# Rotary frequencies, rotary norm gains and layer norm columns laid out by DMAs through a scratch row in memory

## The chip, the cores and the metric

One core of one Trainium2 chip runs the program. The metric is the device time of one execution in microseconds (us); the lower, the better. Weights, inputs and constants lie in the chip's memory when the time starts, and the output has to be back in it when it ends. TensorE is called PE here, VectorE DVE, ScalarE ACT, GpSimd POOL and SyncE SP, as in the profile.

## The reference, cut to what matters

Two layers of a mixer over 512 tokens of 1024 channels, in float32. Each layer projects `rms_norm(x)` by one wide matrix into four branches (a gated MLP A, a pooling branch B, a latent attention C, a stick-breaking attention D), adds them up under gates, and adds a gated embedding. The change touches three small things in it: the frequencies and the gains of the rotary part of branch C, and the layer norm's weight and bias in branch A.

```python
freqs = ROPE_THETA ** (-jnp.arange(half) / half)          # 32 numbers
ang = positions[:, :, None] * freqs                       # cos and sin of it turn q and k
q = rms_norm(q, qn_g); k = rms_norm(k, kn_g)              # 192 gains each, the last 64 of them rotary
v = layer_norm(v, ln_g, ln_b)                             # 512 weights, 512 biases
mixed = einsum('gts,bnsgc->bntgc', w, v) + b_s            # ln_g, ln_b are applied behind this product
```

## The kernel before, in words

Tokens or channels lie on 128 partitions. Every float32 product is made of three passes over operands that are split in a high and a low part (`mm3`, L491 to L493). Weights come as 116 chunks per layer, most of 512 KB, in the order that `chunk_order` writes out by hand. A chunk is loaded by SP into one of four slots (`load`, L397: SP waits there until PE is done with the chunk four places earlier), ACT copies its high part out (L972), POOL subtracts to get the low part (L464, L466), and PE multiplies. Every engine has its instructions in one fixed order, and they meet in semaphores only.

The change lies in `front`, the first part of a layer. Its chunks are lat0 to lat3 (the latents of branch C), av0 to av3 (the values of branch A, 24 matmuls each), bx3 to bx0 (branch B), bz0, and so on. What happens there besides, layer 0:

- SP, behind av0's loads: the frequencies as a column (`freq`, L416), four pieces of the positions (L418), and the whole table of constants (`c_st`, L420, 838 columns). Behind av1's loads, where `ROWS_BY` says: the layer norm's weights and biases as 8 rows of 128 (`ln_t`, L426) and a bias row spread over all partitions (`rows`, L428).
- DVE: `constants_taken` (L1355 to L1363) and `gain_rows` (L1398 to L1401), which puts the rotary gains on the diagonal of `gain_d`; `freq_b` (L1412). Then the norm's root per token, and the latents' variances, which ACT turns into roots (L1018); then the latents are scaled out of PSUM (L1428 to L1432).
- PE, in the middle of av1 (layer 0 only): a transpose of `freq_b` (L514) spreads the frequencies along the free axis of every partition. DVE copies 32 of them out of PSUM (`freq_row`, L1441) and makes the angles in `rope_angles` (L1368 to L1377).
- PE, between av2 and av3 (both layers), in `rope_rows`: a transpose of `ln_t` into columns (L575) and a product of `ones` with `gain_d` (L576), which spreads the gains over all partitions. DVE takes both out of PSUM (`ln_col`, L1456, and `gain_row`, L1457) at step 3 of the ladder below.
- DVE takes the reciprocal of the root row `r_b` (L1444) and then climbs a ladder of eight steps, one per tile of x: `n_t` (L1449, x times gain times 1/root), ACT copies its high part (`h_hi`, L1025), and DVE subtracts for the low part (`h_lo`, L1332). PE's bx3 needs one tile of `h_lo` every three matmuls. Between `h_hi` 3 and 4 ACT also converts chunk bx2, and POOL follows with bx2's low part.

The readers of the three things come later: `mix_off` (L1565) reads `ln_col` and `rows`, and `rope_tables` behind it multiplies cosines and sines by `gain_row`.

Of the kernel before, what the change touches and what calls it, by code (L numbers as in the profile page):

```python
# [7 lines left out]
F32 = mybir.dt.float32  # L8
# [7 lines left out]
P = 128  # L16
# [53 lines left out]
ROWS_BY = "av2"  # L70
# [29 lines left out]
FREQ_AT = 2 * 512  # L100
# [24 lines left out]
def build(nc, x_in, p_in, pos_in, w_in, par_in, rows_in, const_in, out):  # L125
    ctx = ExitStack()
    with ctx:
# [21 lines left out]
        gain_row = sb("gain_row", [P, 2, 2, HALF])  # L149
# [5 lines left out]
        gain_d = sb("gain_d", [P, 2 * ROPE])  # L155

# [11 lines left out]
        def plan(start, stop, *items):  # L168
# [22 lines left out]
        vn_hi, vn_lo, rows, mix_off, ln_t = plan(  # L191
            36, 58, ("vn_hi", [TB, SEQ], F32R), ("vn_lo", [TB, SEQ], F32R), ("rows", [SEQ], F32),
            ("mix_off", [G, P], F32), ("ln_t", [P], F32))
# [9 lines left out]
        pos_i, pos_f, freq = plan(22, 23, ("pos_i", [TB], I32), ("pos_f", [TB], F32), ("freq", [G + 1], F32))  # L203
        ang, turns, freq_b = plan(22.5, 24, ("ang", [TB, HALF], F32), ("turns", [TB, HALF], F32), ("freq_b", [P], F32))
        (freq_row,) = plan(21.5, 22, ("freq_row", [HALF], F32))
# [50 lines left out]
        def sems(names):  # L256
            return [sem(n) for n in names.split()]

        x_loaded = [sem(f"x_loaded{d}") for d in range(KD)]
        pos_loaded, par_loaded, const_loaded, rows_loaded, p_loaded, out_stored = sems(  # L260
            "pos_loaded par_loaded const_loaded rows_loaded p_loaded out_stored")
# [6 lines left out]
        ones_made, consts_made, rope_args, rope_sines, freq_made, freq_ready, freq_taken = sems(  # L268
            "ones_made consts_made rope_args rope_sines freq_made freq_ready freq_taken")
        hx_hi_made, hx_made, n_squared, n_summed, n_split, n_total, n_root = sems(  # L270
            "hx_hi_made hx_made n_squared n_summed n_split n_total n_root")
        gain_diag, gain_ready, gain_taken, h_scaled, h_hi_made, h_made = sems(
            "gain_diag gain_ready gain_taken h_scaled h_hi_made h_made")
# [116 lines left out]
        def _(sync):  # L390
# [25 lines left out]
            sync.dma_start(freq[:], const_in[:, CC["inv_win"].start:CONSTS]).then_inc(pos_loaded, 16)  # L416
# [65 lines left out]
        def _(pe):  # L482
# [20 lines left out]
            def project_rows(l, name, i, hi, lo, b, n=SEQ, rope_frequencies=False, taken=None):  # L503
# [64 lines left out]
            def rope_rows(l):  # L568
# [3 lines left out]
                if l == 0:  # L572
                    pe.wait_ge(freq_taken, after(0))
# [1391 lines left out]
```

## Time and profile before

| | |
|---|---|
| median of 3 runs | 1360.32 us (1359.97 to 1360.63) |
| the profiled execution | 1360.18 us |
| its span in the trace | 1358.4 us |
| PE busy | 1351.6 us, 99% of the span |
| granted PE clock | full in all 40 slices of the page |
| DVE, ACT, POOL busy | 702.0, 560.5, 607.3 us |
| moved by DMA | 126.32 MB |

The span runs from the first to the last recorded instruction; the execution's own time is 1.8 us longer. Matmuls are pipelined: one of 512 columns is shown with 0.39 us, but the next starts 0.23 us behind it, so what PE spends on a piece of work is read from the starts. "Idle before" in brackets is time in which the engine did nothing ahead of that instruction, with whoever ended it.

### The profile page before, as it was taken

How to read it: one execution, taken by the hardware profiler on the slowest of the kernel's cores; microseconds unless marked ns; L12 is line 12 of the kernel's file. 1: busy time of each engine (PE TensorE's matmuls, PEld its weight loads, DVE VectorE, ACT ScalarE, POOL GpSimd, SP SyncE). 2: the span in 40 equal slices, each digit the busy share in tenths (PEclk: the TensorE clock that was granted, in tenths of full speed). 3: DMA queues.
4: the chain of work that ended last, by engine and by line, in shares of the span. 5: the costliest groups of instructions: out<-in, count | busy, mean ns of one | idle time of the engine just before them, and what ended most of it. 6: DMA issues, size and time to landing. Idle time of an engine off the chain costs nothing.

```text
span 1358.4 us, 16146 instructions
## 1 busy us (share of the span) xinstructions
PE 1351.6 (99%) x6401; PEld 1137.2 (84%) x6401; DVE 702.0 (52%) x1065; ACT 560.5 (41%) x870; POOL 607.3 (45%) x455
## 2 busy tenths in 40 slices
PE   9999999999999999999999999999999999999998
PEld 8788888888888888888888888888888888888887
DVE  7996445145553223274779955451445432333743
ACT  6365454255552222224444554443555322222242
POOL 3444252444444445454565542334333444544543
PEclk9999999999999999999999999999999999999999
DMA  7222222223222333333333231223222233333332
GB/s 208 93 86 94 63 78 76 91 82 90 81 78 93 94 106 96 109 95 96 102 105 94 85 94 63 78 75 97 78 78 81 90 95 105 96 93 110 103 97 94
DMA packets 68268, 126.32 MB, mean 93 GB/s; under 512 B 9040, under 2 KB 37984, under 8 KB 68192
## 3 DMA queue, kind: packets, MB, share of 16 engines
q1 hardware_dynamic: 66960, 124.72, 30.0%
q8 instruction: 51, 0.84, 0.3%
q10 hardware_dynamic: 1232, 0.55, 0.1%
q14 instruction: 25, 0.20, 0.1%
HBM read 123.15 MB, written 2.10 MB: 92 GB/s over the span
## 4 chain that ended last, share of the span: by engine, by line
PE 97%; DVE 2%; ACT 1%; POOL 0%; issue 0%; DVEq 0%
PE ps L491 31%; PE ps L493 31%; PE ps L492 31%; PE ps L764 1%; PE ps L699 1%; PE ps L800 1%; PE ps L686 1%; PE ps L541 0%; PE ps L551 0%; PE ps L582 0%; DVE n_t L1449 0%; PE ps L556 0%; DVE h_lo L1332 0%; DVE r_b L1444 0%; ACT w_hi L972 0%; PE ps L618 0%
## 5 line engine op out<-in xcount | busy, mean ns | idle before, releaser
L464 POOL TENSOR_TENSOR w_lo<-w_raw,w_hi 128x512 fp32r<-128x512 f32 x222 | 305.6, 1377 | 724.7 <-ACT w_hi L972 724.6
L491 PE MATMUL ps<-h_hi,w_hi 128*128 128x512 f32 (+1 forms) x1160 | 453.0, 390 | 1.0 <-DVE h_lo L1332 1.0
L493 PE MATMUL ps<-h_hi,w_lo 128*128 128x512 f32 (+1 forms) x1160 | 450.5, 388 | 0.0
L492 PE MATMUL ps<-h_lo,w_hi 128*128 128x512 f32 (+1 forms) x1160 | 450.3, 388 | 0.0
L972 ACT ACTIVATE w_hi<-w_raw 128x1024 fp32r<-128x1024 f32 x227 | 238.6, 1054 | 174.2 <-PE ps L493 168.6
L466 POOL TENSOR_TENSOR w_lo<-w_raw,w_hi 128x512 fp32r<-128x512 f32 x222 | 303.8, 1369 | 0.0
L491 PEld LDWEIGHTS ps<-h_hi,w_hi 128*128 128x128 f32 x1160 | 217.9, 188 | 46.7 <-DVE h_lo L1332 2.6
L493 PEld LDWEIGHTS ps<-h_hi,w_lo 128*128 128x128 f32 x1160 | 217.9, 188 | 44.9
L492 PEld LDWEIGHTS ps<-h_lo,w_hi 128*128 128x128 f32 x1160 | 218.0, 188 | 43.3
L1767 DVE SCALAR_TENSOR_TENSOR m_part<-th,ps 128x512 f32<-128x512 f32 x48 | 33.0, 688 | 238.0 <-PE ps L493 237.9
L1197 ACT ACTIVATE th<-ps 128x512 f32<-128x512 f32 x48 | 28.7, 598 | 183.5 <-PE ps L493 183.5
L491 PE MATMUL ps<-act_hi,w_hi 128*128 128x512 f32 x192 | 75.3, 392 | 0.0
L493 PE MATMUL ps<-act_hi,w_lo 128*128 128x512 f32 x192 | 74.9, 390 | 0.0
L492 PE MATMUL ps<-act_lo,w_hi 128*128 128x512 f32 x192 | 74.8, 389 | 0.0
L492 PE MATMUL ps<-m_lo,w_hi 128*128 128x512 f32 x128 | 49.8, 389 | 0.0
L493 PE MATMUL ps<-m_hi,w_lo 128*128 128x512 f32 x128 | 49.8, 389 | 0.0
L491 PE MATMUL ps<-m_hi,w_hi 128*128 128x512 f32 x128 | 49.8, 389 | 0.0
L493 PEld LDWEIGHTS ps<-act_hi,w_lo 128*128 128x128 f32 x192 | 36.0, 188 | 7.6
L492 PEld LDWEIGHTS ps<-act_lo,w_hi 128*128 128x128 f32 x192 | 36.1, 188 | 7.3
L491 PEld LDWEIGHTS ps<-act_hi,w_hi 128*128 128x128 f32 x192 | 36.1, 188 | 7.3
L491 PE MATMUL ps<-w_hi,act_hi 128*128 128x512 f32 (+1 forms) x96 | 37.0, 386 | 0.4 <-POOL w_lo L466 0.4
L1592 DVE SCALAR_TENSOR_TENSOR merged<-th_b,ps 128x512 f32<-128x512 f32 x16 | 11.0, 685 | 50.9 <-PE ps L493 50.9
(329 smaller groups left out, 1997.1 us busy)
## 6 DMA issues: line engine op xcount, KB each, us to landing
w_raw<-w_in SPq DMA_DIRECT2D x180, 512.0 KB, 3.5
w_raw<-w_in SPq DMA_DIRECT2D x92, 128.0 KB, 2.4
w_raw<-w_in SPq DMA_DIRECT2D x36, 256.0 KB, 3.0
x<-x_in SPq DMA_DIRECT2D x8, 256.0 KB, 4.8
w_raw<-w_in SPq DMA_DIRECT2D x32, 64.0 KB, 2.2
out_x<-x SPq DMA_DIRECT2D x7, 256.0 KB, 3.9
p_raw<-p_in SPq DMA_DIRECT2D x2, 512.0 KB, 4.4
w_raw<-w_in ACTq DMA_DIRECT2D x4, 128.0 KB, 3.0
```

Source lines behind the costliest of these rows:

```text
L464: pool.tensor_tensor(w_lo_t[s][:, 0:4, :], w_raw_t[s][:, 0:4, :], w_hi_t[s][:, 0:4, :].bitcast(F32), ALU.subtract)
L466: pool.tensor_tensor(w_lo_t[s][:, 4:8, :], w_raw_t[s][:, 4:8, :], w_hi_t[s][:, 4:8, :].bitcast(F32), ALU.subtract).then_inc(w_lo_made, 1)
L491: pe.matmul(o, a_hi, b_hi, start=first, stop=False, skip_group_check=skip)
L492: pe.matmul(o, a_hi, b_lo, start=False, stop=False, skip_group_check=skip)
L493: return pe.matmul(o, a_lo, b_hi, start=False, stop=last, skip_group_check=skip)
L686: last = pe.matmul(ps[:, s:s + keys], q[at_, b * P:keys], k[at_, 0:keys], start=False, stop=q is qr_lo, skip_group_check=True)
L699: last = pe.transpose(ps[:, o:o + P], prob[:, i:i + P], ident[:])
L764: last = pe.transpose(ps[:, b * 512 + t * P:b * 512 + (t + 1) * P], i, ident[:])
L800: last = pe.transpose(ps[:, o:o + P], sp[:, i:i + P], ident[:])
L972: act.activation(w_hi_t[s][:, 0:n, :], w_raw_t[s][:, 0:n, :], ACT.Copy).then_inc(w_hi_made, 1)
L1197: act.activation(th[:, i % 4, :], bank(b), ACT.Tanh, scale=0.5).then_inc(g_tanh, 1)
L1767: dve.scalar_tensor_tensor(o, th[:, i % 4, :], 1.0, bank(b), ALU.add, ALU.mult).then_inc(y_taken, 1)
```

## The change

Nothing of the three is laid out by PE and DVE any more; DMAs do it.

- A scratch row of 288 numbers in memory (`table_row`) takes the 32 frequencies and the rotary gains of both layers (2 x 2 x 64), written by DMAs from memory to memory, one element of 4 bytes per descriptor (`store_row`). `load_table` makes SP wait until they are stored and loads the row into all partitions (`table`): the frequencies behind av1's loads, the gains behind bz0's.
- `ln_col` is loaded directly, transposed, by a DMA of 128 x 8 elements of 4 bytes. It and `rows` move from av2's place in SP's order to bx0's (`ROWS_BY`).
- Of the constants only the identity and the mask, keep and edge columns are read (128 and 193 of 838 columns), by two DMAs.
- Gone: the transposes and the product on PE (L514, L575, L576) with their waits, and on DVE `gain_d`, `freq_b`, `freq_row`, `ln_col` and `gain_row`.

```diff
-ROWS_BY = "av2"
+ROWS_BY = "bx0"
...
-FREQ_AT = 2 * 512
+FREQ_AT = 2 * DEPTH * ROPE
+TABLE = FREQ_AT + HALF
...
+        table_row = nc.dram_tensor("table_row", (TABLE,), F32).ap()
+
+        def gain_of(l, u):
+            o = (2 * l + u) * ROPE
+            return table[:, o:o + ROPE].rearrange("p (a c) -> p a c", a=2)
...
             load(0, "av0")
-            sync.dma_start(freq[:], const_in[:, CC["inv_win"].start:CONSTS]).then_inc(pos_loaded, 16)
+            def store_row(start, source):
+                n = source.shape[0]
+                sync.dma_start(table_row[start:start + n].rearrange("(p u) -> p u", u=1), source,
+                               allow_slow_non_contiguous=True).then_inc(row_stored, 16)
+
+            def load_table(start, stop, stored):
+                sync.wait_ge(row_stored, 16 * stored)
+                sync.dma_start(table[:, start:stop], table_row[start:stop].partition_broadcast(P)).then_inc(table_loaded, 16)
+
+            sync.dma_start(c_st[:, CC["ident"]], const_in[:, CC["ident"]]).then_inc(const_loaded, 16)
+            from_mask = slice(CC["mask_d"].start, CC["inv_win"].start)
+            sync.dma_start(c_st[:, from_mask], const_in[:, from_mask]).then_inc(const_loaded, 16)
+            store_row(FREQ_AT, const_in[0:HALF, CC["freq"]])
             for t in range(TB):
                 sync.dma_start(pos_i[:, t:t + 1], pos_in[t * P:(t + 1) * P].rearrange("(p u) -> p u", u=1)).then_inc(
                     pos_loaded, 16)
-            sync.dma_start(c_st[:], const_in).then_inc(const_loaded, 16)
             for l in range(DEPTH):
                 for name in ORDER:
                     if name == ROWS_BY:
                         if l:
                             sync.wait_ge(*end_of(l - 1, "wo7"))
-                        sync.dma_start(ln_t[0:2 * G, :], rows_in[l, 0:2].rearrange("u (g p) -> (u g) p", p=P)).then_inc(
-                            rows_loaded, 16)
+                        sync.dma_start(sm("ln_col"), rows_in[l, 0:2].rearrange("u (g p) -> p (u g)", p=P),
+                                       allow_slow_non_contiguous=True).then_inc(rows_loaded, 16)
...
                         load(l, name)
+                    if l == 0 and name == "av1":
+                        load_table(FREQ_AT, TABLE, 1)
+                    if l == 0 and name == "bx2":
+                        for k in range(DEPTH):
+                            for u, part in enumerate(("qr", "kr")):
+                                c = k * PARAMS + PC[part].start
+                                store_row((2 * k + u) * ROPE, par_in[0:ROPE, c:c + 1])
+                    if l == 0 and name == "bz0":
+                        load_table(0, FREQ_AT, 1 + 2 * DEPTH)
...
-                    if rope_frequencies and u:
-
-                        pe.wait_ge(freq_made, after(0))
-                        pe.wait_ge(lat_taken, after(0))
-                        pe.transpose(ps[:, FREQ_AT:FREQ_AT + P], freq_b[:], ident[:]).then_inc(freq_ready, 1)
...
-            def rope_rows(l):
-
-                pe.wait_ge(gain_diag, after(l))
-                pe.wait_ge(lat_taken, after(l))
-                if l == 0:
-                    pe.wait_ge(freq_taken, after(0))
-                pe.wait_ge(rows_loaded, (l + 1) * 32)
-                pe.transpose(ps[:, 2 * 512 + P:2 * 512 + P + 2 * G], ln_t[0:2 * G, :], ident[0:2 * G, 0:2 * G])
-                pe.matmul(bank(2, P), ones[:], gain_d[:], start=True, stop=True).then_inc(gain_ready, 1)
...
-                dve.wait_ge(const_loaded, 16)
+                dve.wait_ge(const_loaded, 32)
...
-            def gain_rows(l):
-
-                dve.tensor_scalar(gain_d[:, 0:ROPE], ident[:, 0:ROPE], col(l, "qr"), None, ALU.mult)
-                dve.tensor_scalar(gain_d[:, ROPE:P], ident[:, 0:ROPE], col(l, "kr"), None, ALU.mult).then_inc(
-                    gain_diag, 1)
+            def pool_gains(l):
+
...
-                    dve.wait_ge(pos_loaded, 16 * (TB + 1))
-                    dve.tensor_scalar(freq_b[:], ones[:], freq[:, G:G + 1], None, ALU.mult).then_inc(freq_made, 1)
...
                 if l == 0:
-                    dve.wait_ge(freq_ready, after(0))
-                    dve.tensor_copy(freq_row[:], ps[:, FREQ_AT:FREQ_AT + HALF]).then_inc(freq_taken, 1)
-                    dve.wait_ge(freq_taken, after(0))
+                    dve.wait_ge(pos_loaded, 16 * TB)
+                    dve.wait_ge(table_loaded, 16)
                     rope_angles()
...
-                    if k == 3:
-                        dve.wait_ge(gain_ready, after(l))
-                        dve.tensor_copy(sm("ln_col"), ps[:, 2 * 512 + P:2 * 512 + P + 2 * G])
-                        dve.tensor_copy(gain_row[:].rearrange("p q a c -> p (q a c)"), bank(2, P)).then_inc(
-                            gain_taken, 1)
...
                     if l == 0:
                         dve.wait_ge(rope_sines, after(0))
+                        dve.wait_ge(table_loaded, 32)
```

How the instructions move is shown at the two places of layer 0 that the prediction speaks of. First SP's queue from av0's last loads to av2's, before and then with the change (`w_raw_49` to `w_raw_51` are the slots of av0, av1 and av2; a shape is partitions x elements, and in brackets stands what the row waits for):

```order
L397 DMA w_raw_49<-w_in 128x2x128 x3
L416 DMA freq<-const_in 128x5
L418 DMA pos_i<-pos_in 128x1 x4
L420 DMA c_st<-const_in 128x838
L397 DMA w_raw_50<-w_in 128x2x128 [waits slot_done1]
L397 DMA w_raw_50<-w_in 128x2x128 x3
L426 DMA ln_t<-rows_in 8x128
L428 DMA rows<-rows_in 128x512
L397 DMA w_raw_51<-w_in 128x2x128 [waits slot_done2]
```

```order
L400 DMA w_raw_49<-w_in 128x2x128 x3
L430 DMA c_st<-const_in 128x128
L432 DMA c_st<-const_in 128x193
L422 DMA table_row<-const_in 32x1
L435 DMA pos_i<-pos_in 128x1 x4
L400 DMA w_raw_50<-w_in 128x2x128 [waits slot_done1]
L400 DMA w_raw_50<-w_in 128x2x128 x3
L428 DMA table<-table_row 128x32 [waits row_stored]
L400 DMA w_raw_51<-w_in 128x2x128 [waits slot_done2]
```

The store of the frequencies goes out three places behind av0, and the table's load, with a new wait, stands ahead of av2's loads, where the two row loads stood.

Second DVE from the sum of the rotary key's squares to the reciprocal of the root row, before and then with the change:

```order
L1437 TENSOR_REDUCE small<-n_t 128x4 [waits dve_step]
L1441 COPY freq_row<-ps 128x32 [waits freq_ready,dve_step]
L1368 CAST pos_f<-pos_i 128x4 [waits freq_taken]
L1370 TENSOR_TENSOR ang<-pos_f,freq_row 128x128 [waits dve_step]
L1371 TENSOR_SCALAR turns<-ang 128x128 [waits dve_step]
...
L1444 RECIPROCAL r_b<-r_b 128x512
```

```order
L1440 TENSOR_REDUCE small<-n_t 128x4 [waits dve_step]
L1376 CAST pos_f<-pos_i 128x4 [waits table_loaded,pos_loaded,dve_step]
L1378 TENSOR_TENSOR ang<-pos_f,table 128x128 [waits dve_step]
L1379 TENSOR_SCALAR turns<-ang 128x128 [waits dve_step]
L1380 TENSOR_SCALAR turns<-turns 128x128 [waits dve_step]
...
L1446 RECIPROCAL r_b<-r_b 128x512
```

The copy that waited for PE's transpose is gone; the cast of the positions waits for two DMAs in its place.

## Rows read from the trace of the kernel before

**Rows 1.** The page, part 4: shares of the chain that ended last, by engine.

```profile
PE 97%; DVE 2%; ACT 1%; POOL 0%; issue 0%; DVEq 0%
```

**Rows 2.** Windows of PE: bounds and length us, PE busy (matmuls), then the other engines.

```profile
37.89:43.33 5.44, 5.44 (x25) 4.50 (x24) 5.23 (x8) 1.06 (x1) 2.53 (x2) 1.00 0.35 99
43.33:49.60 6.27, 6.27 (x29) 4.97 (x28) 6.13 (x12) 4.06 (x6) 0.81 (x1) 1.00 0.30 85
718.16:724.44 6.28, 6.28 (x30) 4.97 (x28) 6.21 (x9) 3.36 (x5) 3.29 (x2) 1.00 0.28 86
```

**Rows 3.** Timeline of PE around L514, layer 0 (start us, us, engine, line, op).

```profile
35.01 0.39 PE L493 MATMUL ps<-w_hi,act_lo 128*128 128x512 f32 x1
...
35.58 0.39 PE L492 MATMUL ps<-w_lo,act_hi 128*128 128x512 f32 x1
```

**Rows 4.** Waits of PE: line and whom it waited for, us in total, times, longest.

```profile
PE ps L491 <- DVE h_lo L1332: 1.0, 3, 0.4
```

**Rows 5.** Timeline of PE over chunk bx3 of layer 0.

```profile
49.60 0.39 PE L491 MATMUL ps<-h_hi,w_hi 128*128 128x512 f32 x1
...
56.27 0.48 PE L491 MATMUL ps<-h_hi,w_hi 128*128 128x512 f32 x1
```

**Rows 6.** Timeline of DVE from the latents to h_lo, layer 0 (in brackets: idle before).

```profile
31.51 0.20 DVE L1426 RECIPROCAL small<-small 128x8 f32<-128x8 f32 x1 [0.39 <-ACT small L1018]
...
34.40 0.42 DVE L1437 TENSOR_REDUCE small<-n_t 128x4 f32<-128x256 f32 x1
...
35.62 0.19 DVE L1441 COPY freq_row<-ps 128x32 f32<-128x32 f32 x1 [0.80 <-PE ps L514]
...
36.06 0.74 DVE L1368 CAST pos_f<-pos_i 128x4 f32<-128x4 int32 x1 [0.24 <-DVE freq_row L1441]
...
47.61 0.16 DVE L1456 COPY small<-ps 128x8 f32<-128x8 f32 x1
...
47.88 0.74 DVE L1449 SCALAR_TENSOR_TENSOR n_t<-x,par,r_b 128x512 f32<-128x512 f32 x1
...
49.26 1.66 DVE L1449 SCALAR_TENSOR_TENSOR n_t<-x,par,r_b 128x512 f32<-128x512 f32 x1
...
50.85 1.78 DVE L1332 TENSOR_TENSOR h_lo<-n_t,h_hi 128x512 fp32r<-128x512 f32 x1
```

**Rows 7.** Timeline of POOL beside it.

```profile
33.96 1.55 POOL L464 TENSOR_TENSOR w_lo<-w_raw,w_hi 128x512 fp32r<-128x512 f32 x1
...
35.48 1.30 POOL L466 TENSOR_TENSOR w_lo<-w_raw,w_hi 128x512 fp32r<-128x512 f32 x1
...
48.79 1.59 POOL L464 TENSOR_TENSOR w_lo<-w_raw,w_hi 128x512 fp32r<-128x512 f32 x1 [6.79 <-ACT w_hi L972]
```

**Rows 8.** Timeline of ACT around the root of the latents, layer 0.

```profile
30.26 1.12 ACT L972 ACTIVATE w_hi<-w_raw 128x1024 fp32r<-128x1024 f32 x1
31.21 0.27 ACT L1018 ACTIVATE small<-small 128x8 f32<-128x8 f32 x1
```

**Rows 9.** Timeline of DVE, the last two h_lo of layer 1.

```profile
727.07 1.48 DVE L1332 TENSOR_TENSOR h_lo<-n_t,h_hi 128x512 fp32r<-128x512 f32 x2
```

**Rows 10.** Timeline of SP's DMA issues, in stretches (start us, us from first to last issue).

```profile
15.36 0.47 SPq L416 DMA_DIRECT2D freq<-const_in  x1
...
21.93 0.37 SPq L397 DMA_DIRECT2D w_raw<-w_in  x1
...
38.31 5.77 SPq L397 DMA_DIRECT2D w_raw<-w_in  x2
...
49.80 0.33 SPq L397 DMA_DIRECT2D w_raw<-w_in  x1
```

**Rows 11.** DMA issues of the whole span: count, KB each, median us from issue to landing.

```profile
out_x<-x SPq DMA_DIRECT2D x7, 256.0 KB, 3.9
...
pos_i<-pos_in SPq DMA_DIRECT2D x4, 0.5 KB, 3.6
```

**Rows 12.** The tile rows: durations ns min/median/max, first and last start us.

```profile
L1565 DVE SCALAR_TENSOR_TENSOR mix_off<-ps,small,rows x8: 343/344/351, 97.5 to 770.9; 128x128 f32<-128x128 f32 x8
```

More of the change, by code:

```diff
@@ L148, in build @@
         cs_tok = sb("cs_tok", [P, TB, 2, HALF])
-        gain_row = sb("gain_row", [P, 2, 2, HALF])
+        table = sb("table", [P, TABLE])
         q_cos = sb("q_cos", [P, TB, 2, HALF])
@@ L190, in build @@
             ("ckvn_lo", [SEQ], F32R))
-        vn_hi, vn_lo, rows, mix_off, ln_t = plan(
+        vn_hi, vn_lo, rows, mix_off = plan(
             36, 58, ("vn_hi", [TB, SEQ], F32R), ("vn_lo", [TB, SEQ], F32R), ("rows", [SEQ], F32),
-            ("mix_off", [G, P], F32), ("ln_t", [P], F32))
+            ("mix_off", [G, P], F32))
         lat_t, krs, r_b, n_t, xh = plan(
@@ L202, in build @@
         (krr,) = plan(83, 84, ("krr", [TB, 2, HALF], F32))
-        pos_i, pos_f, freq = plan(22, 23, ("pos_i", [TB], I32), ("pos_f", [TB], F32), ("freq", [G + 1], F32))
-        ang, turns, freq_b = plan(22.5, 24, ("ang", [TB, HALF], F32), ("turns", [TB, HALF], F32), ("freq_b", [P], F32))
-        (freq_row,) = plan(21.5, 22, ("freq_row", [HALF], F32))
+        pos_i, pos_f = plan(22, 23, ("pos_i", [TB], I32), ("pos_f", [TB], F32))
+        ang, turns = plan(22.5, 24, ("ang", [TB, HALF], F32), ("turns", [TB, HALF], F32))
         (c_st,) = plan(16, 20, ("c_st", [CONSTS], F32))
@@ L501, in project, with project_rows @@
                 last.then_inc(done(l, name), 1)
-            def project_rows(l, name, i, hi, lo, b, n=SEQ, rope_frequencies=False, taken=None):
+            def project_rows(l, name, i, hi, lo, b, n=SEQ, taken=None):
                 w_hi, w_lo = chunk(l, name)
@@ L599, in front @@
                 project_rows(l, "av0", 0, hx_hi, hx_lo, 4, taken=(n_root, after(l)))
-                project_rows(l, "av1", 1, hx_hi, hx_lo, 4, rope_frequencies=l == 0)
+                project_rows(l, "av1", 1, hx_hi, hx_lo, 4)
                 project_rows(l, "av2", 2, hx_hi, hx_lo, 4)
-                rope_rows(l)
                 project_rows(l, "av3", 3, hx_hi, hx_lo, 4)
                 pe.wait_ge(lat_taken, after(l))
-                pe.wait_ge(gain_taken, after(l))
                 for i in (3, 2, 1, 0):
@@ L1369, in rope_angles @@
                 full = [P, TB, HALF]
-                settle(dve.tensor_tensor(ang[:], over(pos_f[:], full, 2), over(freq_row[:], full, 1), ALU.mult))
+                settle(dve.tensor_tensor(ang[:], over(pos_f[:], full, 2), over(table[:, FREQ_AT:TABLE], full, 1), ALU.mult))
                 settle(dve.tensor_scalar(turns[:], ang[:], float(1 / (2 * np.pi)), ROUND, ALU.mult, ALU.add))
@@ L1519, in rope_tables @@
                     full, part = [P, TB, 2, HALF], [P, TB, HALF]
-                    dve.tensor_tensor(q_cos[:], over(cos, full, 2), over(gain_row[:, 0], full, 1), ALU.mult)
-                    dve.tensor_tensor(q_sin[:, :, 0, :], sin, over(gain_row[:, 0, 0], part, 1), ALU.mult)
-                    dve.scalar_tensor_tensor(q_sin[:, :, 1, :], sin, -1.0, over(gain_row[:, 0, 1], part, 1), ALU.mult,
+                    dve.tensor_tensor(q_cos[:], over(cos, full, 2), over(gain_of(l, 0), full, 1), ALU.mult)
+                    dve.tensor_tensor(q_sin[:, :, 0, :], sin, over(gain_of(l, 0)[:, 0], part, 1), ALU.mult)
+                    dve.scalar_tensor_tensor(q_sin[:, :, 1, :], sin, -1.0, over(gain_of(l, 0)[:, 1], part, 1), ALU.mult,
                                              ALU.mult)
-                    settle(dve.tensor_tensor(krs[:], krs[:], over(gain_row[:, 1], full, 1), ALU.mult))
+                    settle(dve.tensor_tensor(krs[:], krs[:], over(gain_of(l, 1), full, 1), ALU.mult))
                     dve.tensor_tensor(krr[:], krs[:], over(cos, full, 2), ALU.mult)
@@ L1816, in tail @@
                 if l + 1 < DEPTH:
-                    gain_rows(l + 1)
+                    pool_gains(l + 1)
                 def weighed(d):
```

13 lines of the change are left out of this document (5 added, 8 removed).

## The prediction

> **What bounds the kernel now.** I read the page's chain first: 97% of it is PE, 2% DVE [rows 1]. So work of DVE, ACT, POOL or SP counts only where PE waits for it, and each instruction taken from PE counts in full where PE waits for nothing. Next I read PE's waits: in all of the part that the change touches PE waits for one thing, `h_lo`, three times, 1.0 us in total [rows 4]. The timeline of PE puts these waits into chunk bx3 of layer 0. There the first matmul of the eighth tile starts at 56.27, 6.67 us after that of the first at 49.60 [rows 5]. Matmuls without waits step by 0.227 us: 24 steps of av2 take 5.44 us [rows 2]. The 7 x 3 steps between would take 4.76 us, so bx3 loses 1.91 us to the ladder of `h_lo` on DVE (the refill of PE's pipeline behind each wait is in this number, which the waits' 1.0 us leave out). Layer 1 has no such wait. Hence two questions: how much PE time goes, and how much earlier the ladder of layer 0 is.
>
> **PE's own work.** (a) L514, layer 0: from the matmul before it to the second one behind it 0.57 us [rows 3] instead of two steps, 0.45, so 0.12 us. (b) L575 and L576 in layer 0: 6.27 us from the last matmul of av2 to the first of bx3, where 25 steps take 5.67, so 0.60 us; in layer 1 6.28, so 0.61 us [rows 2]. In layer 0 PE thus comes to bx3 0.72 us earlier, at 48.88, but there it waits for the ladder: (a) and (b) of layer 0 are worth only what the ladder gains. In layer 1 bx3 needs `h_lo` 7 at 724.44 + 21 steps = 729.20, and DVE has it at 727.07 + 1.48 = 728.55 [rows 2, 9]. With PE 0.61 earlier it is needed at 728.59, and DVE loses 0.27 us of copies ahead of it (below), so it is there at 728.28. No wait: layer 1 gains **0.61 us**.
>
> **DVE ahead of the latents, layer 0.** Two products of `gain_d` and `freq_b` go, about half a microsecond. I cost this at nothing: the next step is ACT's root (31.21 to 31.48), which stands behind ACT's conversion of av2 from 30.26 on [rows 8], and DVE is already waiting for it, 0.39 us [rows 6]. It will wait longer.
>
> **DVE from the angles to the ladder, layer 0.** The sum of squares ends at 34.40 + 0.42 = 34.82. Then DVE waits for PE's transpose, copies, waits for itself, and casts the positions from 36.06 on [rows 6]. All of that goes, so the cast can start 1.24 us earlier. I don't take 1.24, because of POOL. The cast of 4 elements took 0.74 us, up to 36.80, just when POOL's second subtraction of av3 ended (35.48 + 1.30 = 36.78) [rows 6, 7]. The same is seen in the ladder: `n_t` at 49.26 takes 1.66 us and `h_lo` at 50.85 1.78, where `n_t` without POOL beside it takes 0.74 [rows 6]; POOL's two subtractions for bx2 start at 48.79 [rows 7]. So while POOL works through a chunk, such an operation of DVE gets in only between two of POOL's, and one each time. With the change the cast comes at 34.82, into POOL's first subtraction of av3, and passes at its end, 33.96 + 1.55 = 35.51 [rows 7]. The product behind it (two operands in SBUF, like `h_lo`) then meets the second one and is held to 36.78. It started at about 36.83 before, so the angles, the reciprocal and the first steps of the ladder come only some 0.1 us earlier. That is the first term's low end; 1.24 is its high end, if the product slips past POOL. I take 0.1, since the row at 36.06 shows the very cast being held.
>
> Then the two copies between the ladder's third and fourth step go: 47.61 to 47.88, 0.27 us [rows 6]. Together 0.37 us at the step where POOL's bx2 comes in. POOL's start hangs on ACT, whose conversion follows `h_hi` 3, ahead of the copies, so POOL moves by 0.1 only. But its first subtraction took 1.59 instead of 1.30 us [rows 7], since the `h_lo` before held it up; that one now ends 0.37 earlier and holds it up less, so POOL's first ends about 0.3 to 0.35 earlier, and with it everything held behind it. Layer 0 gains **0.35 us** (0.1 if POOL gives nothing back, 1.5 = 1.24 + 0.27 if the product slips past). 1.5 is below the 1.91 + 0.72 us that bx3 could give back, so all of it would count.
>
> **The DMAs, costed at nothing, with their cover.** The two loads of constants are shorter and stand first; their reader came behind the whole table before. The frequencies' store is issued third behind av0, two issues of 0.47 after 15.36 [rows 10], at about 16.3. No row shows a transfer from memory to memory. The nearest: 4-byte loads land 3.6 us after issue, stores of the output 3.9 us [rows 11]. So the store lands near 20.2, SP by then has issued av1's loads, issues the table's load and gets to av2's at 21.9 as before [rows 10]; the table lands near 25, 10 us ahead of its reader at 34.82. The four gain stores go out behind bx2's load at 38.31, and bx1's load waits for PE until about 43.7 (the second issue of that row, which ends at 44.08) [rows 10]. `ln_col` (1024 pieces of 4 bytes) and `rows` follow at 44.1, and bx0's load, next on SP, waits for PE until 49.80 [rows 10]: 5.7 us of cover. Their reader comes at 97.5 [rows 12], 53 us later. The gains' table has its reader behind that one. Layer 1 is the same, and its `rows` waits for a chunk that is long done.
>
> **Sum.** 0.61 + 0.35 = 0.96 us less than the profiled execution's 1360.18 (its span of 1358.4 and 1.8 around it): 1359.22. The median of the runs is 0.14 above that execution, so against it I forecast **1359.4 us**. A difference of 0.2%, 2.7 us, is about what a measurement of this kernel can tell from none; this one is 0.07%.
>
> **Rivals.**
>
> *Slower: the store into the scratch row is late and SP's queue stands behind it.* SP's new wait has av2's four loads behind it. Those go out from 21.93 on, 0.47 apart, so the last lands at about 23.4 + 3.6 = 27.0, and ACT converts av2 at 30.26: 3.3 us to spare. Less the table's own issue (0.45), the wait may end 2.8 us after 21.93, at 24.8, so the store may take 8.5 us from issue to landing. Beyond that ACT's conversion, the latents' root behind it, DVE's chain and PE's bx3 shift one for one. To be 2.7 us slower than before it would have to take 8.5 + 2.7 + 1.0 = 12.2 us; with 13 us the time is 1359.4 + 4.5 = 1363.9. Against it: 3.6 and 3.9 us in the nearest rows. For it: none of them is a copy within memory, with its pieces of 4 bytes. Chance 7%. The Trainium skill, "DMA: Bandwidth & Descriptors", section "Anatomy of one DMA", warns that the completion of a write can take surprisingly long "especially when the write target is HBM", and gives about 2.0 us as a transfer's fixed cost; the output stores, which write there too, show 3.9 us [rows 11], which is no sign of more than that.
>
> *Faster: the angles keep the whole 1.24 us,* and layer 0 gains 1.5: 1360.32 - 0.61 - 1.5 = 1358.2. For it: the product is small, and POOL's two subtractions may leave room for two operations. Against it: `h_lo` at 50.85, held directly behind `n_t`. Chance 12%. The Trainium skill, "SBUF — State Buffer", section "SBUF: two separate sides", gives VectorE and GpSimd an exclusive lock on a shared port pair, for the whole instruction, and names operations with two SBUF inputs among those that need it; by that rule the product is held and this rival falls. If even the whole ladder's loss went, 1.91 + 0.72 + 0.61 = 3.2 us would be the most, 1357.1; no row shows where DVE would find that much, so 4%.
>
> *Nothing: PE's earlier arrival is met by waits further on* (for weights that ACT and POOL convert at their own times), and the change gives 1360.3. Against it: nearly every wait of the others there is for PE itself. Chance 9%.
>
> **How the numbers follow.** The forecast has the other 68%: 1358.9 to 1359.9. The two rivals around it reach to 1358.2 and 1360.3; the small rest of the late store (a few tenths of delay) to 1361. So the range is 1358.0 to 1361.0, which leaves out the heavier late store and a gain that I can't name. Faster by over 0.2% means below 1357.6, outside all terms but the whole ladder's: 4%. Slower by over 0.2%, above 1363.0: the late store at full price, 7% (whatever of it is smaller lies within). Within: 89%.
>
> **What would show it.** In the changed profile PE has no row between av2 and av3, and the first matmul of layer 1's bx3 follows the last of av2 in 5.67 us. The cast of the positions starts near 34.85 and lasts to about 35.5, and the product behind it lasts to about 37. PE still waits for `h_lo` in bx3 of layer 0, longer than 1.0 us in total, since it comes 0.72 earlier and the ladder only 0.35. SP issues av2's loads at about 21.9. I am wrong if DVE waits ahead of the cast, if av2's loads start after 24.8, if the product is not held, or if a new wait of PE appears behind bx3.

## The result and the profile after

The changed kernel takes **1363.34 us** in the median of 12 runs (1362.41 to 1363.91), the kernel before in the same session 1360.34 (1359.66 to 1361.72). The ratio is 1.0020, with a 95% interval of 1.0012 to 1.0028: slower by 3.0 us, where 0.9 us faster was forecast. The profiled execution's span went from 1358.4 to 1361.4 us.

The waits of PE come first (line and whom it waited for, us in total, times, longest), of the kernel after:

```profile
PE ps L516 <- DVE h_lo L1340: 3.4, 4, 2.4
...
PE ps L516 <- ACT r_b L1017: 0.7, 1, 0.7
```

`h_lo` was 1.0 us before [rows 4], and the wait for ACT's root row `r_b` is new. PE's timeline, chunk bx3 of layer 0, after:

```profile
55.97 0.50 PE L516 MATMUL ps<-h_hi,w_hi 128*128 128x512 f32 x1 [2.40 <-DVE h_lo L1340]
...
57.36 0.80 PE L516 MATMUL ps<-h_hi,w_hi 128*128 128x512 f32 x1 [0.42 <-DVE h_lo L1340]
57.95 0.63 PE L517 MATMUL ps<-h_lo,w_hi 128*128 128x512 f32 x1
58.38 0.63 PE L518 MATMUL ps<-h_hi,w_lo 128*128 128x512 f32 x1
...
61.05 0.39 PE L516 MATMUL ps<-h_hi,w_hi 128*128 128x512 f32 x1
```

The last row is the first matmul of bx2. It started at 57.05 before, so layer 0 loses 4.0 us up to here. Two things are in that. The ladder of `h_lo` ends 3.28 us later (below). And behind the waits the matmuls step by 0.43 us (57.95 to 58.38) instead of 0.227. The windows of PE after say why (busy time of PE, PEld, DVE, ACT and POOL, then the granted clock, DMA share and GB/s):

```profile
49.30:61.30 12.00, 8.61 (x28) 5.48 (x27) 11.72 (x16) 5.53 (x9) 4.63 (x4) 0.86 0.31 97
...
721.64:727.30 5.66, 5.66 (x26) 4.69 (x25) 5.55 (x7) 3.27 (x5) 2.71 (x2) 1.00 0.60 141
```

The granted clock is 0.86 in the stretch of bx3 (1.00 before): from 57.36 to 60.19 it is 0.50, which is the level of 1.2 instead of 2.4 GHz, after PE had stood still for 2.40 us. The second row is layer 1, from the last matmul of av2 to the first of bx3: 5.66 us, 6.28 before [rows 2]. So the 0.61 us forecast for layer 1 are there, and a wait of 0.4 us for POOL's `w_lo` at the start of that layer is gone: 4.0 - 0.6 - 0.4 = 3.0 us.

Now back along the chain. DVE after, layer 0, from the cast of the positions on:

```profile
36.50 0.69 DVE L1376 CAST pos_f<-pos_i 128x4 f32<-128x4 int32 x1
37.22 1.33 DVE L1378 TENSOR_TENSOR ang<-pos_f,table 128x128 f32<-128x128 f32 x1
...
40.09 1.28 DVE L1383 TENSOR_SCALAR ang<-ang 128x128 f32<-128x128 f32 x1
41.41 1.28 DVE L1384 SCALAR_TENSOR_TENSOR turns<-ang 128x128 f32<-128x128 f32 x1
...
42.86 3.35 DVE L1446 RECIPROCAL r_b<-r_b 128x512 f32<-128x512 f32 x1
...
58.01 1.47 DVE L1340 TENSOR_TENSOR h_lo<-n_t,h_hi 128x512 fp32r<-128x512 f32 x2
```

The same steps of DVE before:

```profile
36.83 0.29 DVE L1370 TENSOR_TENSOR ang<-pos_f,freq_row 128x128 f32<-128x128 f32 x1
...
38.66 0.23 DVE L1375 TENSOR_SCALAR ang<-ang 128x128 f32<-128x128 f32 x1
38.93 0.29 DVE L1376 SCALAR_TENSOR_TENSOR turns<-ang 128x128 f32<-128x128 f32 x1
...
39.39 3.34 DVE L1444 RECIPROCAL r_b<-r_b 128x512 f32<-128x512 f32 x1
...
54.73 1.47 DVE L1332 TENSOR_TENSOR h_lo<-n_t,h_hi 128x512 fp32r<-128x512 f32 x2
```

The reciprocal, with which the way to the ladder ends, is 3.47 us later: the cast starts 0.44 later, the product lasts 1.04 longer, and the two steps at 40.09 and 41.41 last 2.04 longer in all. Those two lie beside POOL's chunk bx3, of the kernel after:

```profile
40.00 1.29 POOL L489 TENSOR_TENSOR w_lo<-w_raw,w_hi 128x512 fp32r<-128x512 f32 x1 [1.59 <-ACT w_hi L980]
41.25 1.29 POOL L491 TENSOR_TENSOR w_lo<-w_raw,w_hi 128x512 fp32r<-128x512 f32 x1
```

Why is the cast late, with 1.24 us of work gone ahead of it? ACT after:

```profile
26.44 1.06 ACT L980 ACTIVATE w_hi<-w_raw 128x1024 fp32r<-128x1024 f32 x1 [5.80 <-DMA w_raw<-w_in]
...
28.93 0.67 ACT L1017 ACTIVATE r_b<-ps,eps 128x512 f32<-128x512 f32 x1
```

ACT before:

```profile
23.71 1.06 ACT L972 ACTIVATE w_hi<-w_raw 128x1024 fp32r<-128x1024 f32 x1 [2.74 <-DMA w_raw<-w_in]
...
27.26 0.69 ACT L1009 ACTIVATE r_b<-ps,eps 128x512 f32<-128x512 f32 x1 [0.97 <-PE ps L566]
```

The weights of av1 arrive 2.7 us later. The root row stands behind their conversion on ACT; it had 0.97 us to spare and is now 1.67 us late. What stands behind it in ACT's order comes as much later: the conversion of av2 at 31.92 (30.26 before) and the latents' root at 32.87 (31.21 [rows 8]). DVE has time in hand when it waits for the root row itself, but for the latents' root it waits here:

```profile
33.16 0.20 DVE L1429 RECIPROCAL small<-small 128x8 f32<-128x8 f32 x1 [0.74 <-ACT small L1026]
```

This step stood at 31.51 before [rows 6]. So DVE comes 1.65 us late to the sum of squares ahead of the cast (36.05, 34.40 before [rows 6]), and 1.65 less the 1.24 us of removed work, and 0.03 from small steps, is the 0.44 above. So the question is what held up av1's weights. SP's issues after (start, us from first to last issue):

```profile
16.41 0.60 SPq L422 DMA_DIRECT2D table_row<-const_in  x1
...
19.10 2.85 SPq L400 DMA_DIRECT2D w_raw<-w_in  x4
23.55 0.34 SPq L428 DMA_DIRECT2D table<-table_row  x1
23.94 15.26 SPq L400 DMA_DIRECT2D w_raw<-w_in  x10
```

av1's four loads go out from 19.10 to 21.95. The first goes out 0.85 us later than before (18.25), which the root row's 0.97 to spare would have covered; the weights come 2.7 later. For hardly anything moves. In the windows after, the last two numbers are DMA share and GB/s:

```profile
19.00:20.00 1.00, 1.00 (x7) 0.93 (x5) 1.00 (x2) 1.00 (x3) 0.00 (x0) 1.00 0.29 29
20.00:21.00 1.00, 1.00 (x6) 0.94 (x5) 1.00 (x3) 0.64 (x1) 0.28 (x1) 1.00 1.18 64
21.00:22.00 1.00, 1.00 (x6) 0.93 (x5) 1.00 (x2) 0.00 (x0) 1.00 (x1) 1.00 0.02 6
22.00:23.00 1.00, 1.00 (x6) 0.93 (x6) 0.97 (x2) 0.00 (x0) 1.00 (x1) 1.00 0.00 0
```

The same four microseconds before, in one window:

```profile
19.00:23.00 4.00, 4.00 (x22) 3.71 (x21) 3.97 (x6) 1.97 (x3) 1.95 (x1) 1.00 0.86 247
```

The store, in the list of DMA issues after (KB, us from issue to landing):

```profile
table_row<-const_in SPq DMA_DIRECT2D x1, 0.1 KB, 7.1
```

Its 128 bytes land at 23.5 (16.41 + 7.1), and only about then do the other transfers go on.

### The profile page after: what moved, and what is told of

Same layout as the page of the kernel before. It is cut to its first block, busy times and chain, and to the rows that moved or that the text cites. A ratio compares the mean times of both kernels' runs of the same rounds, so it can differ in the third digit from the quotient of the medians.

```text
span 1361.4 us, 16123 instructions
## 1 busy us (share of the span) xinstructions
PE 1351.9 (99%) x6394; PEld 1136.9 (84%) x6394; DVE 701.0 (51%) x1055; ACT 560.0 (41%) x870; POOL 606.8 (45%) x455
## 4 chain that ended last, share of the span: by engine, by line
PE 95%; DVE 2%; SPq 1%; ACT 1%; DMA 1%; issue 0%; ACTq 0%
PE ps L516 31%; PE ps L518 31%; PE ps L517 31%; PE ps L772 1%; SPq L400 1%; PE ps L707 1%; PE ps L808 1%; PE ps L694 1%; DVE n_t L1451 0%; DMA w_raw<-w_in 0%; DVE h_lo L1340 0%; ACT w_hi L980 0%; DMA par<-par_in 0%; DVE r_b L1446 0%; SPq L403 0%
```

## The experiments

Theory A: the store of the 32 frequencies, in pieces of 4 bytes, holds up the transfers behind it; av1's weights, the root row and the ladder follow. Theory B: SP's new wait for that store, with av2's loads behind it (the rival of the prediction). Theory C: the two shorter loads of the constants, or the table's broadcast. In the code, "..." stands for what is left out. The times of each run stand against the kernel before in the same session.

**The store alone.** The kernel before, and behind its load of the frequencies:

```
+ sync.dma_start(scratch[0:HALF].rearrange("(p u) -> p u", u=1), const_in[0:HALF, CC["freq"]],
+                allow_slow_non_contiguous=True).then_inc(row_stored, 16)
```

> The kernel before, with the store of the 32 frequencies into a scratch row added behind the load of freq; nobody reads the row. Theory A, the store of 4-byte pieces holds up the transfers behind it on SP's queue: av1's weights are there near 26.4 instead of 23.7, ACT makes the root row near 28.9 instead of 27.3, DVE's angles meet POOL's subtractions, and the time is 1362 to 1364. Theory B, SP's new wait ahead of av2's loads is what costs: there is no such wait here, so 1360.3 to 1360.8. Theory C, the shorter and split loads of the constants ahead of it do it: 1360.3 too.

1365.5 us, ratio 1.0038 (1.0026 to 1.0051), above the 1362 to 1364 of theory A and far above the others. ACT in this run:

```profile
27.57 1.06 ACT L977 ACTIVATE w_hi<-w_raw 128x1024 fp32r<-128x1024 f32 x1 [7.11 <-DMA w_raw<-w_in]
```

One transfer of 128 bytes that nobody reads costs 5.3 us (before: 1360.16), more than the change as a whole, which takes work away beside it. The store is the cause; constants, table and SP's wait aren't needed for it.

**The same 128 bytes in one piece,** at the same place, from a contiguous row:

```
+ sync.dma_start(scratch[0:HALF].rearrange("(u n) -> u n", u=1), rows_in[0, 2, 0:HALF].rearrange("(u n) -> u n", u=1)).then_inc(row_stored, 16)
```

> The kernel before, with a store of the same 128 bytes within memory at the same place, but from 32 numbers that lie side by side. If theory A holds because of the 32 pieces of 4 bytes: 1360.3 to 1360.8, and av1's weights are there near 24. If it holds because the transfer's target is memory, whatever its pieces: as with the pieces, 1362 to 1364. Theories B and C: 1360.3 to 1360.8.

1361.66 us, ratio 1.0012 (1.0003 to 1.0021), above the 1360.3 to 1360.8 expected and below 1362. The store lands 3.8 us after issue, av1's conversion starts at 24.78, and the root row is not late (27.27). 1.5 us are left. In the profiled execution (1361.18) the ladder ends 0.98 us later than before (57.18, not 56.20), and one angle step of DVE, at 39.24 beside POOL's bx3, takes 1.25 us instead of 0.23; the remaining half microsecond has no row of its own. So the pieces matter, though even this transfer is not free here.

**SP's wait moved.** The change, with the table's load and its wait behind av3:

```
- if l == 0 and name == "av1":
+ if l == 0 and name == "av3":
      load_table(FREQ_AT, TABLE, 1)
```

> The changed kernel with the load of the frequencies' table, and SP's wait ahead of it, moved from behind av1's loads to behind av3's; the store stays where it is. Theory A: av1's weights are late all the same, 1363.0 to 1363.7 (the changed kernel: 1363.3). Theory B: av2's loads go out near 21.9 again, and the time falls to 1359.4 to 1360.3.

1363.86 us, ratio 1.0027 (1.0016 to 1.0037), just above theory A's 1363.0 to 1363.7. No load of av2 waits for the store any more, but av1's conversion starts at 26.65 and the root row at 29.13, as late as with the change. Theory B falls.

**The store moved.** The change, with the store behind av1's loads and the table's load behind av3:

```
- store_row(FREQ_AT, const_in[0:HALF, CC["freq"]])
...
  if l == 0 and name == "av1":
+     store_row(FREQ_AT, const_in[0:HALF, CC["freq"]])
+ if l == 0 and name == "av3":
      load_table(FREQ_AT, TABLE, 1)
```

> The changed kernel with the store of the frequencies moved behind av1's loads, and the table's load behind av3's. Theory A: av1's weights are there by 23.7 or earlier, the root row is made near 27.3, and the time is what was predicted for the change, 1359.0 to 1359.8; av2's loads, now behind the store, land near 28, before ACT converts them at 30.3. Theory C: av1 is late all the same, 1363.3.

1359.23 us, ratio 0.9995 (0.9986 to 1.0003), some 4 us less than with the change, by the place of one 128-byte transfer. DVE in this run:

```profile
34.87 0.69 DVE L1377 CAST pos_f<-pos_i 128x4 f32<-128x4 int32 x1
35.59 1.33 DVE L1379 TENSOR_TENSOR ang<-pos_f,table 128x128 f32<-128x128 f32 x1
```

The cast was forecast near 34.85 to 35.5 and the product to about 37: 34.87 to 35.56, and 36.92. PE comes to bx3 at 48.84 (48.88 forecast), waits 1.5 us for `h_lo`, keeps its clock at 1.00 and comes to bx2 at 56.70, 0.35 earlier than before: the forecast's gain of layer 0. Here the kernel does what the prediction said of it, and takes about what it said (1359.4).

**No store at all.** The frequencies and gains come as a fourth row of `rows_in`:

```
- sync.wait_ge(row_stored, 16 * stored)
- sync.dma_start(table[:, start:stop], table_row[start:stop].partition_broadcast(P)).then_inc(table_loaded, 16)
+ sync.dma_start(table[:, start:stop], rows_in[0, 3, start:stop].partition_broadcast(P)).then_inc(table_loaded, 16)
...
- store_row(FREQ_AT, const_in[0:HALF, CC["freq"]])
...
-             store_row((2 * k + u) * ROPE, par_in[0:ROPE, c:c + 1])
```

> The changed kernel without any store: the frequencies and the rotary gains come laid out as one more row of rows_in, and the two loads of the table read that row directly, with no scratch and no wait. Theory A (the stores in 4-byte pieces are the whole harm): av1's weights are in by 23.8, the first root row of ACT at 27.3, PE waits for h_lo as in the run with the store behind av1's loads, time 1358.9 to 1359.6. Theory C (the split and late loads of the constants, or the table's broadcast itself, cost something): 1361 or more, with av1's conversion later than 24.5.

1359.13 us, ratio 0.9990 (0.9981 to 0.9998); av1's conversion at 23.07. The stores are the whole harm: theory C falls.

**The store on ACT's queue,** behind ACT's first weight loads (issued at 3.24 us):

```
- store_row(FREQ_AT, const_in[0:HALF, CC["freq"]])
...
+ act.dma_start(table_row[FREQ_AT:TABLE].rearrange("(p u) -> p u", u=1), const_in[0:HALF, CC["freq"]],
+               allow_slow_non_contiguous=True).then_inc(row_stored, 16)
```

> The changed kernel with the frequencies' store issued on ACT's queue behind its first weight loads instead of on SP's queue, the rest as in the change. Theory A in its narrow form (the store holds up only what stands behind it on its own queue): av1's weights arrive as before the change, ACT converts them by 24, time 1358.9 to 1360.0. In its wide form (the small pieces hold up all 16 DMA engines, whichever queue sends them): some transfer of x or of the first weights that is in flight then lands 3 to 5 us late, the DMA rate falls below 40 GB/s for 2 to 4 us, and the time is 1361 or more.

1365.93 us, ratio 1.0034 (1.0021 to 1.0048). In the windows of this run the standstill has moved along with the store:

```profile
7.00:8.00 1.00, 1.00 (x7) 0.95 (x6) 0.91 (x2) 0.15 (x1) 1.00 (x1) 1.00 0.10 12
8.00:9.00 1.00, 1.00 (x6) 0.93 (x6) 1.00 (x2) 0.00 (x0) 0.24 (x1) 1.00 0.05 15
9.00:10.00 1.00, 0.61 (x3) 0.22 (x2) 0.12 (x1) 0.00 (x0) 0.00 (x0) 1.00 0.01 2
```

The next microsecond has 24 GB/s, the one behind it 229. SP's loads of `x`, on another queue, stop too, and PE waits 4.9 us for the first `act_hi` it lacks. The narrow form of theory A falls: the store holds up the DMA engines, not its queue alone. The Trainium skill, "DMA: Bandwidth & Descriptors", section "Issuing engines are not separate DMA queues", says that all issuers' transfers run on the same 16 engines; the trace agrees.

**The pieces apart.** The kernel before with the first run's store, but each element 512 bytes from the next:

```
- scratch = nc.dram_tensor("scratch", (HALF,), F32).ap()
+ scratch = nc.dram_tensor("scratch", (HALF, 128), F32).ap()
...
- sync.dma_start(scratch[0:HALF].rearrange("(p u) -> p u", u=1), const_in[0:HALF, CC["freq"]],
+ sync.dma_start(scratch[:, 0:1], const_in[0:HALF, CC["freq"]],
                 allow_slow_non_contiguous=True).then_inc(row_stored, 16)
```

> The kernel before, with the same store as in the run with the store alone (32 elements of 4 bytes, one out of each row of the constants), but each element written to a place of its own 512 bytes apart in memory instead of 32 neighbours. If neighbouring 4-byte writes get in each other's way in memory, the store lands in about 4 us as the one in one piece did, av1's conversion on ACT starts near 24.8, time 1360.2 to 1361.7. If it is the number of pieces, or their size, whatever their place: it lands in 6 to 7.5 us, av1's conversion at 26.5 to 27.6, time 1363.5 to 1366.

1360.61 us, ratio 0.9999 (0.9989 to 1.0008). DMA issues of this run (KB each, us from issue to landing):

```profile
scratch<-const_in SPq DMA_DIRECT2D x1, 0.1 KB, 3.8
```

The same line of the run with the 32 neighbours:

```profile
scratch<-const_in SPq DMA_DIRECT2D x1, 0.1 KB, 6.7
```

As many pieces, as small, read from the same places: with 512 bytes between them they land in 3.8 us and cost 0.1 us, next to each other in 6.7 and cost 5.3. So it is neither the number nor the size of the pieces alone but that they are written side by side. The Trainium skill, same page, section "Specifications", notes that transfers below 512 bytes do a read-modify-write. Neighbours would then work on the same bytes in turn and pieces 512 bytes apart would not, which fits both rows; no run shows that step itself. Nor is the transfer apart without any effect: av1's conversion still starts 1.2 us later than before (24.91), 0.75 of it because SP issues av1's loads later (19.00, not 18.25), but the root row's 0.97 to spare covers nearly all of that (27.40, not 27.26). The change itself with its pieces apart was not run.

**The angles out of the ladder's way.** The change, store and all, with this block of DVE moved behind the layer norm's `xh`:

```
  if l == 0:
      dve.wait_ge(pos_loaded, 16 * TB)
      dve.wait_ge(table_loaded, 16)
      rope_angles()
```

> The changed kernel, with the frequencies' store where the change has it, but with DVE's positions, angles and their reduction in layer 0 moved from ahead of the latents' square roots to behind the layer norm's xh, off the way to the ladder of h_lo. Theory A (the store holds up av1's loads, ACT's root row comes 1.7 us late, and the angles are then held by GpSimd's chunk bx3 for some 3 us more): only the 1.7 us of the root row is left in front of the ladder, the 3 us of held angles go from it; the ladder ends within 0.5 us of where the kernel before has it or ahead of it, PE waits for h_lo less than 1.2 us in all, its granted clock stays at 1.00 in 49 to 62, and the time is 1357.5 to 1359.7. Rival D (the late root row alone sets the ladder, the held angles lie beside other waits): PE waits for h_lo over 2 us in all and the time stays at 1361.5 or above. Rival E (the late angles are waited for behind bx3, by the rotary part): PE shows a new wait further on, and the time is 1360 to 1363 with no wait in bx3.

1361.71 us, ratio 1.0008 (0.9999 to 1.0017). The ladder ends at 54.98, 1.2 us ahead of before, although the root row is still late: PE waits 0.4 us for `h_lo`, the clock is 1.00 over bx3. So the late root row alone doesn't set the ladder: rival D falls, and the angles between the two do. The run takes away the angles' own 2.7 us together with what POOL adds to them, so how much the holding is stands in the rows above alone (0.44, 1.04 and 2.04 us). But the time lies above the range given: PE waits 2.1 us further on, at 81.28. That is the time and the new wait of rival E; whom PE waits for shows in the next run.

**The same without a store.**

> Both edits together: no store, and the angles behind the layer norm's xh. If the held angles and the root row are the two things in front of the ladder, as theory A has it, the ladder is then ahead of PE in the whole of bx3, the 1.91 us that bx3 lost in the kernel before and the 0.72 us by which PE comes earlier both count, with 0.61 in layer 1: 1360.2 - 3.2 = 1357.0, range 1356.5 to 1357.8, no wait for h_lo in layer 0. Rival E (the rotary part waits for the late angles): 1358.5 or more, with a new wait of PE. Rival F (the ladder is bound by its own held steps n_t and h_lo beside GpSimd's bx2): 1358.3 to 1359.3, with waits for h_lo still there.

1360.33 us, ratio 0.9997 (0.9989 to 1.0006), 1.2 more than with the angles in their place. No wait for `h_lo` is left in layer 0, as forecast. Then DVE,

```profile
79.91 0.74 DVE L1329 SCALAR_TENSOR_TENSOR ckvn_lo<-ps,par,ckvn_hi 128x512 fp32r<-128x512 f32 x1
```

and PE,

```profile
80.75 0.55 PE L501 MATMUL ps<-w_hi,ckvn_hi 128*128 128x512 f32 x1 [2.15 <-issue]
81.10 0.63 PE L502 MATMUL ps<-w_lo,ckvn_hi 128*128 128x512 f32 x1
```

The profile names nobody for this wait ("issue"), but PE goes on 0.1 us after `ckvn_lo` ends at 80.65, which DVE makes behind the angles. The step of 0.43 us follows again (81.10 to 81.53; granted clock 0.89 from 75 to 90), whereas behind the same wait of the run before (2.14 us, at 81.28) the clock stays at 1.00. It is not the rotary part that waits for the angles, as rival E had it; it is what stands behind them on DVE.

**Further back on DVE,** no store in either: ahead of `mix_off`, and ahead of the low parts of v.

> No store (the table is read from a fourth row of rows_in) and the angles moved still further back, from behind xh to behind b_low of group 1, ahead of mix_off at about 96.6, where DVE waited 0.57 us for PE in the run without a store, and 1.2 us for ACT's sines a little later. Theory A with the reading of the run before (the ladder was free of waits there, and ckvn_lo, behind the angles on DVE, became the next thing PE waited for): ckvn_lo comes at about 78, ahead of PE at 78.6, so bx3 keeps its whole gain: 1360.2 - 3.2 = 1357.0, range 1356.5 to 1357.9, no wait of PE between 49 and 90. Rival G (the angles now make mix_off, the gates and the rotary tables late): a wait of PE between 95 and 125, time 1358.3 or more.

> As the last one, with the angles ahead of pool_lo of group 1 and the four act_lo of v (at about 84) instead. In the run without a store PE's weight loads wait 0.3 us for act_lo there, so nothing stands between these steps and PE, and PE is 1.3 us earlier: the angles' 2 to 4 us count nearly in full, minus what PE's other work covers. Theory A: ckvn_lo is in time, a wait of 1.5 to 3.5 us for act_lo or its like between 85 and 95, time 1358.3 to 1360. If DVE has slack there after all: 1357.0 to 1357.8, as the last one should give.

1360.77 us (1.0004, 0.9995 to 1.0012) and 1363.6 us (1.0021, 1.0013 to 1.0030), the second above both of its ranges. Waits of PE in the first:

```profile
PE ps L501 <- DVE mix_t L1561: 2.1, 1, 2.1
...
PE ps L501 <- DVE mix_off L1548: 1.0, 1, 1.0
```

and in the second:

```profile
PE ps L501 <- DVE act_lo L1325: 4.5, 1, 4.5
```

In the first there is indeed no wait from 49 to 90, so bx3 kept its whole gain, and it was given back at the next place where PE meets DVE (rival G). In the second more went than the angles are worth: there they last 6.8 us instead of 2.7, since POOL holds five of them.

**The angles on POOL,** ahead of its chunk av2, no store (15 steps, not the 12 of the expectation; the products and sums in two steps each):

```
+ if l == 0 and name == "av2":
+     pool.wait_ge(pos_loaded, 16 * TB)
+     pool.wait_ge(table_loaded, 16)
+     rope_angles()
  pool.wait_ge(w_hi_made, after(c))
```

> No store (the table is read from a fourth row of rows_in), and the angles taken from DVE altogether: GpSimd computes them ahead of its chunk av2, in 12 small steps, where it waited 3.9 us (27.7 to 31.56) for ACT's conversion in the run without a store. The reading of the last runs: DVE's 5 us of angles cost PE time wherever they stand, because DVE is a second bound all through layer 0; off DVE the ladder comes 4 us earlier, ckvn_lo and mix_off are in time too, and PE loses nothing in bx3: 1360.4 - 3.2 = 1357.2, range 1356.5 to 1357.9, no wait of PE in layer 0 but the ones that the kernel before has behind it. Rival H (a small step of GpSimd takes 0.9 us or more, so that av2's w_lo is over 4 us late): PE waits for w_lo of av2, time 1360 or more. Rival I (GpSimd's steps hold up on_diag and the latents' chain on DVE, and the ladder ends no earlier than without the store): waits for h_lo remain, 1358.5 to 1359.5.

1358.72 us, ratio 0.9986 (0.9977 to 0.9995), the best of all, and still 1.5 above the forecast. POOL in this run:

```profile
27.88 0.20 POOL L472 CAST pos_f<-pos_i 128x4 f32<-128x4 int32 x1
...
35.65 0.30 POOL L484 TENSOR_SCALAR turns<-turns 128x128 f32<-128x128 f32 x1
35.92 1.30 POOL L506 TENSOR_TENSOR w_lo<-w_raw,w_hi 128x512 fp32r<-128x512 f32 x1
...
43.06 1.74 POOL L508 TENSOR_TENSOR w_lo<-w_raw,w_hi 128x512 fp32r<-128x512 f32 x1
```

DVE:

```profile
38.51 3.45 DVE L1451 SCALAR_TENSOR_TENSOR n_t<-x,par,r_b 128x512 f32<-128x512 f32 x2
41.88 1.78 DVE L1357 TENSOR_TENSOR h_lo<-n_t,h_hi 128x512 fp32r<-128x512 f32 x1
43.69 1.66 DVE L1451 SCALAR_TENSOR_TENSOR n_t<-x,par,r_b 128x512 f32<-128x512 f32 x1
```

DVE's reciprocal starts at 35.12, 4.15 us earlier than in the run without a store (39.27). But the small steps take POOL 8.1 us, and its chunks av2, av3 and bx3 follow without a gap up to 44.8, right beside the ladder's first steps, which they hold: 6.89 us for these three rows, where three `n_t` and one `h_lo` take some 2.9 unheld (1.42 for the first two, then 0.69 and 0.75). The ladder's last step ends at 55.70, only 0.2 us earlier than without the store. POOL's `w_lo` is in time for PE (rival H falls), and the range of rival I is what came, by another mechanism: not `on_diag` but the ladder itself was held. The Trainium skill, "SBUF — State Buffer", section "SBUF: two separate sides", gives VectorE and GpSimd an exclusive lock on a shared port pair for a whole instruction, on VectorE's side for operations in a two-port mode or, against a GpSimd operation that reads SBUF, with two SBUF inputs. The trace agrees for the product of the angles (two inputs, 1.33 us beside POOL, 0.29 without). A cast of 4 elements is held as well (0.69 us in the changed kernel, to 37.19, where POOL's step ends at 37.16; 0.16 where POOL is idle), while DVE's reciprocal of 128x512 takes 3.35 us from 35.12 right beside POOL's chunks, no more than elsewhere; whether the cast runs in such a mode no run shows.

## Why the prediction was wrong

The step that failed is **"The DMAs, costed at nothing, with their cover"**. It took the store for a transfer like its neighbours and landed it at 20.2 from rows of 3.6 and 3.9 us [rows 11]; it landed at 23.5. It then asked only who *waits* for the store: SP, and av2's loads behind SP. It did not ask which transfers are in flight *beside* it. They were av1's weights, and no price of the sum or bound of the range held a transfer that stops others: with the store there the DMA engines move 25 GB/s over 19 to 23 us instead of 247, the weights come 2.7 us late, and the ladder 3.28. The 0.85 us by which SP issues av1's loads later weren't in the sum either.

**The slower rival** had the store right and the place wrong. 7.1 us lies within the 8.5 it allowed, so by its own threshold nothing should have come of it, and SP's wait indeed costs nothing (1363.86 with it moved away). The 7% stood on one door; the delay came through another, ACT's root row behind av1's conversion, which had 0.97 us to spare. I read ACT's root of the latents [rows 8], with 3.3 us to spare for av2's weights, and not its root row 4 us earlier on the same engine (27.26), which waits behind av1's. None of the four signs of being wrong appeared: the cast has no wait ahead of it, av2's loads start at 23.94, the product is held, and no new wait of PE stands behind bx3. The new one, for `r_b`, stands ahead of it; the signs looked only where the prediction had thought of trouble. That the time is close to the rival's 1363.9 is chance: that one needed a store of 13 us.

**Layer 1's 0.61 us** were right: 5.66 us between av2 and bx3 against 6.28.

**Layer 0's (a) and (b):** PE reaches bx3 at 49.54 instead of the forecast 48.88; the wait for the root row, 0.7 us, took nearly all of it. With the store behind av1's loads both come back.

**The angles held by POOL:** right where the store is out of the way (product from 35.59 to 36.92). With the late root row the same lock cost more: the cast was 0.44 later, the product was held again, and two later angle steps met POOL's chunk bx3. The forecast treated POOL's place as fixed beside a chain that moves by tenths; moved by half a microsecond, the chain ran into the next chunk and lost 2.04 us more.

**Not in the forecast:** the step of 0.43 us behind the long wait. The ladder's 3.28 us became 4.0 for PE.

**The sum** was right for what it added up: with the store moved the kernel takes 1359.23 us, without it 1359.13, and 1359.4 was forecast. Against the kernel before only the second can be told from no change, and barely (0.9981 to 0.9998).

Open is what of the 3.0 us is the clock and what the ladder. An estimate from rows: from bx3's first matmul on the seventh tile to the first of bx2 PE takes 2.25 us after (58.80 to 61.05) and 1.58 before (55.47 to 57.05), each time right behind its `h_lo`. So of layer 0's 4.0 us some 0.7 would be the clock and 3.3 the ladder; no run takes one away and leaves the other.

## What to carry to other kernels

A transfer's price isn't only its own landing: list what is in flight on any queue between its issue and its landing, and who has least to spare behind those. Lay data out through memory in pieces only where no weights are on the way, or keep the pieces apart; here 512 bytes between them, or a place behind the loads in question, took the whole loss away. And where two engines hold each other up, an edit that shifts one by half a microsecond is priced by the next collision, not by the shift.

## What the runs showed of the hardware

- 32 neighbouring pieces of 4 bytes, copied within memory, land 6.7 to 7.2 us after issue on SP's queue ahead of av1's loads, 5.9 behind them and 5.1 on ACT's queue. Ahead of av1's loads the DMA engines then move 0 to 64 GB/s in all for some 4 us (up to 80 GB/s in the run with the store alone), with the store on ACT's queue 2 to 24; behind av1's loads 10 to 117, which costs PE nothing. The DMA share in one of these windows is 1.18 at 64 GB/s, where before the change 1.04 went with 325: the engines count as busy and bring little.
- The same 32 pieces 512 bytes apart, or 128 bytes in one piece, land in 3.8 us; the rate is lower there too, 67 to 97 GB/s, but for 2 to 3 us.
- Four stores of 64 neighbouring pieces (the gains) land 6.5 us after issue in the median. The load of `ln_col` behind them, in layer 0, takes 7.5 us, and 3.7 in the run without stores; nothing waits for it, as the prediction's cover has it.
- PE's matmuls step by 0.43 instead of 0.227 us (granted clock 0.50) for some 3 us behind a wait of 2.40 us (bx3, after) and of 2.15 us (`ckvn_hi`, angles behind `xh`). Behind waits of 2.14 us at the same place (angles late, with the store) and of 2.15 us (angles ahead of `mix_off`) the clock stays at 1.00. So the length of the wait alone doesn't decide it, and no run shows what does.
- Small steps of POOL on 128x128 take 0.3 to 0.9 us each, 8.1 us for 15 that wait for one another; unheld, DVE does the same angles in 2.7 us (2.56 from 36.83 to 39.39 before, and a cast of 0.16).
